# Last modulation unit asked for later, low parts all on VectorE, c spread by TensorE, new order of loads and sums

**Trace summary.** The page is one execution under the profiler, slowest core; times in us unless marked ns, Lnnn a source line. Parts: engine busy times, 40 slices in busy tenths (PEclk is TensorE's granted clock), DMA queues, the critical chain, the costliest instruction groups (busy, mean ns, idle before and its releaser), DMA issues. The chain is left out here.

```text
span 534.5 us, 7848 instructions; the slowest of 8 cores (517.3 to 534.5 us)
## 1 busy us (share of the span) xinstructions
PE 472.3 (88%) x3219; PEld 268.4 (50%) x3219; DVE 285.4 (53%) x585; ACT 152.3 (29%) x358; POOL 58.1 (11%) x27
## 2 busy tenths in 40 slices
PE   5869999979887798999999999999898972999972
PEld 1348873656556533333343455677643742667410
DVE  0299972699998554364655622296734140642303
ACT  2343232333234103322223200512143330323401
POOL 0030003404600000000000010044600000000000
PEclk8779998899979698898888888989999995789998
DMA  8999999992999999999999999999960009999991
GB/s 197 325 339 304 259 320 348 341 329 97 313 300 342 342 343 351 339 344 312 351 348 335 350 337 328 336 335 343 341 217 0 2 1 309 328 334 337 342 357 62
DMA packets 22807, 154.19 MB, mean 288 GB/s; under 512 B 2676, under 2 KB 3756, under 8 KB 4340
## 3 DMA queue, kind: packets, MB, share of 16 engines
q1 hardware_dynamic: 20896, 151.27, 84.0%
q10 hardware_dynamic: 1876, 2.43, 2.4%
HBM read 153.42 MB, written 0.27 MB: 288 GB/s over the span
## 5 line engine op out<-in xcount | busy, mean ns | idle before, releaser
L1256 DVE CUSTOM_DVE_ANT_0 ada_buf<-ada_buf,cact,prm 128x1024 f32<-128x1024 f32 x96 | 130.1, 1394 | 36.1 <-DMA ada_buf<-ada_w 36.1
L942 PE MATMUL psum<-raw,h_f 128*98 128x512 f32 x208 | 105.5, 665 | 0.3 <-ACT h_f L624 0.3
L1452 DVE SCALAR_TENSOR_TENSOR taps<-psum,prm,taps 128x96 f32<-128x96 f32 (+1 forms) x176 | 38.7, 293 | 83.3 <-ACT taps L782 83.3
L942 PEld LDWEIGHTS psum<-raw,h_f 128*98 128x98 f32 x208 | 37.1, 184 | 57.4 <-issue 56.7
L1102 PE MATMUL psum<-raw,h_f 128*64 128x256 f32 x480 | 58.9, 401 | 0.0
L1093 PE MATMUL psum<-raw,h_f 128*32 128x128 f32 x960 | 32.7, 292 | 13.8 <-DMA raw<-w_halves 13.4
L1102 PEld LDWEIGHTS psum<-raw,h_f 128*64 128x64 f32 x480 | 34.7, 144 | 20.0 <-issue 3.8
L782 ACT ACTIVATE taps<-psum,prm 128x96 f32<-128x96 f32 (+1 forms) x88 | 29.5, 415 | 49.7 <-PE psum L1075 33.4
L495 POOL TENSOR_TENSOR diag<-ident,mod 128x512 f32<-128x512 f32 x8 | 10.2, 1281 | 261.5 <-PE psum L886 117.2
L1093 PEld LDWEIGHTS psum<-raw,h_f 128*32 128x32 f32 x960 | 27.5, 117 | 20.9 <-issue 17.6
L477 POOL TENSOR_TENSOR w_lo<-raw,w_hi 128x2048 fp32r<-128x2048 f32 x4 | 21.0, 5255 | 90.5 <-ACT w_hi L552 90.5
(11 more groups left out here) (147 smaller groups left out, 558.8 us busy)
## 6 DMA issues: line engine op xcount, KB each, us to landing
raw<-w_halves SPq DMA_DIRECT2D x94, 1024.0 KB, 27.0
ada_buf<-ada_w SPq DMA_DIRECT2D x48, 1024.0 KB, 20.5
xt<-x_win SPq DMA_DIRECT2D x2, 1024.0 KB, 12.8
bias<-rel_scratch ACTq DMA_DIRECT2D x2, 294.0 KB
cact<-c_row ACTq DMA_DIRECT2D x1, 512.0 KB, 10.5
x<-x_loc ACTq DMA_DIRECT2D x1, 392.0 KB
prm<-params ACTq DMA_DIRECT2D x1, 384.5 KB, 15.5
out<-xn SPq DMA_DIRECT2D x2, 128.0 KB, 2.3
```

The costliest lines, as they stand in the source:

```text
L942: last = M(psum[0:t, bank], h_f[:, k, 0:t], raw_half(h)[:, cols], start=(k == 0), stop=(k == DK - 1))
L1256: op = V.tensor_tensor_reduce(place[:, j], place[:, j], cact[:], 1.0, col("ada_b", mod_at(layer, part, m)), ALU.mult, ALU.add, mod_col(lay ...
L1452: op = V.scalar_tensor_tensor(out=tap, in0=psum[:, TR_AT[c % 2], t_in * j + back:t_in * j + back + t], scalar=col("ff", w), in1=tap, op0=A ...
```

**Old kernel.**

| | us |
|---|---|
| median of 3 runs | 530.71 (529.8 to 532.38) |
| the profiled execution's own time | 536.25 |
| its span on the slowest core | 534.5 (cores 517.3 to 534.5) |
| PE busy / PE weight load / DVE / ACT / POOL | 472.3 / 268.4 / 285.4 / 152.3 / 58.1 |
| large loads and all else moved | 154.19 MB, mean 288 GB/s |
| PE, mean granted clock of this core | 0.896 |

**Computes.**

```python
c_act = silu(c)
for layer in range(2):
    mod = c_act @ ada_w[layer] + ada_b[layer]          # 1024 -> 6 * 1024
    sh1, sc1, g1, sh2, sc2, g2 = split(mod, 6)
    h = rmsnorm(x, norm_g[layer, 0]) * (1 + sc1) + sh1
    y = diff_attention(h, ...) if layer == 0 else conformer_conv(h, ...)
    x = x + g1 * y
    h = rmsnorm(x, norm_g[layer, 1]) * (1 + sc2) + sh2
    a = causal_dwconv(h @ w_up, w_dw) + b_dw           # 1024 -> 2 * 2816, 3 taps
    g, val = split(a, 2)
    x = x + g2 * ((silu(g) * val) @ w_down)            # 2816 -> 1024
out = rmsnorm(x, final_g)
```

**Modification.**

- `load_units(47)` moves from behind up1 chunk 3 to behind up1 chunk 10; units 44 to 46 are summed in rounds 0 to 2 of up1 (before: 44 to 47 in rounds 2 to 5), unit 47 in round 8. The second gate product of the last residual moves into dn1.
- In attention the loads have a new order (weights ahead of some units), and the sums of VectorE too. The low parts of v move from GpSimd to VectorE; the far part of the bias moves from GpSimd to ScalarE, one head at a time.
- c comes in as one row of 4 KB, and TensorE spreads it over the 128 partitions (before: a broadcast load of 512 KB). The parameters come in two parts, and VectorE waits for the first only at unit 0.
- The products for the relative bias follow the sums of squares instead of standing between them.

```diff
@@ -393,43 +397,44 @@
             load_half("k", 1, 1)
             load_units(7)
             load_half("q", 0, 0)
+            load_half("q", 0, 1)
             load_units(8)
-            load_half("q", 0, 1)
+            load_half("q", 1, 0)
             load_units(9)
             load_after("v", 0, 0, ("k", 0, 0))
-            load_half("q", 1, 0)
+            load_half("q", 1, 1)
             load_units(10)
-            load_half("q", 1, 1)
-            load_units(11, 12)
             load_after("v", 0, 1, ("k", 0, 1))
-            load_units(13, 14)
+            load_units(11, 12, 13)
             load_after("v", 1, 0, ("k", 1, 0))
-            load_units(15)
+            load_units(14, 15)
+            load_after("v", 1, 1, ("k", 1, 1))
+            load_units(16)
             load_after("o", 0, 0, ("q", 0, 0))
-            load_units(16, 17)
-            load_after("v", 1, 1, ("k", 1, 1))
+            load_units(17)
+            load_after("o", 1, 0, ("q", 0, 1))
             load_units(18)
-            load_after("o", 1, 0, ("q", 0, 1))
+            load_after("up0", 0, 0, ("v", 0, 0))
             load_units(19)
-            load_after("up0", 0, 0, ("v", 0, 0))
-            load_units(20, 21)
             load_after("o", 0, 1, ("q", 1, 0))
+            load_units(20)
+            load_after("o", 1, 1, ("q", 1, 1))
+            load_units(21)
+            load_after("up0", 0, 1, ("v", 0, 1))
             load_units(22, 23)
-            load_after("o", 1, 1, ("q", 1, 1))
-            load_units(24, 25)
-            load_after("up0", 0, 1, ("v", 0, 1))
-            load_units(26)
+            load_after("up0", 2, 0, ("v", 1, 0))
+            load_units(24)
             sp.wait_ge(logit_mm, 2 * HEADS)
             load_half("up0", 1, 0)
-            load_units(27)
+            load_units(25)
             load_half("up0", 1, 1)
+            load_units(26, 27)
+            load_after("up0", 2, 1, ("v", 1, 1))
             load_units(28)
-            load_after("up0", 2, 0, ("v", 1, 0))
+            load_after("up0", 3, 0, ("v", 1, 1))
             load_units(29)
-            load_after("up0", 2, 1, ("v", 1, 1))
+            load_half("up0", 3, 1)
             load_units(30)
-            load_after("up0", 3, 0, ("v", 1, 1))
-            load_half("up0", 3, 1)
             load_units(31)
             load_half("up0", 4, 0)
             load_half("up0", 4, 1)
@@ -456,8 +461,10 @@
                     load_half(*CHUNKS[n], half)
                 if n <= ATT_CHUNKS + SLOTS + 6:
                     load_units(37 + n - ATT_CHUNKS - SLOTS)
-                if CHUNKS[n][0] == "up1" and CHUNKS[n][1] < 4:
+                if CHUNKS[n][0] == "up1" and CHUNKS[n][1] < 3:
                     load_units(44 + CHUNKS[n][1])
+                if CHUNKS[n] == ("up1", UPS - 1):
+                    load_units(47)
             for half in range(2):
 
@@ -470,20 +477,6 @@
             G = nc.gpsimd
 
             G.memset(ones[:], 1.0).then_inc(setup, 1)
-
-            def lo(h):
-
-                pool.wait_ge(hi_done, pieces_before(h) + 1)
-                G.tensor_tensor(lo_half(h), raw_half(h), f(hi_of(h)[:]), ALU.subtract).then_inc(lo_done, 1)
-
-            def far_bias(half):
...
 
@@ -496,16 +489,7 @@
                                 mod_col(*GATES[g], 4 * half, 4).unsqueeze(2).broadcast_to([P, 4, P]), ALU.mult)\
                  .then_inc(diag_ready, 1)
 
-            far_bias(0)
-            far_bias(1)
-            pool.wait_ge(lo_done, 16)
-            lo(HALF["v", 0, 0])
-            lo(HALF["v", 0, 1])
-            gate_diag(0, 0)
-            lo(HALF["v", 1, 0])
-            lo(HALF["v", 1, 1])
-            gate_diag(0, 1)
-            for g in (1, 2):
+            for g in range(3):
                 gate_diag(g, 0)
                 gate_diag(g, 1)
             for n, m in enumerate(POOL_TILES):
@@ -522,12 +506,8 @@
             A = nc.scalar
             own = Steps()
 
-            act.dma_start(cact[:], c_row[0:1].partition_broadcast(P).rearrange("p o d -> p (o d)")).then_inc(c_in, 16)
-            act.dma_start(prm[:], params).then_inc(prm_in, 16)
-            act.dma_start(onehot[:], consts[0:N_BUCKETS, 0:RELS]).then_inc(consts_in, 16)
-            act.dma_start(tab[:, 0:HEADS], table).then_inc(consts_in, 16)
-            act.dma_start(ident[:], consts[:, RELS:RELS + P]).then_inc(ident_in, 16)
-            act.dma_start(maskt[0:LOCAL], key_mask).then_inc(mask_in, 16)
+            act.dma_start(c_sb[:], c_row).then_inc(c_in, 16)
+            act.dma_start(prm[:, 0:EARLY_COLS], params[:, 0:EARLY_COLS]).then_inc(prm_in, 16)
 
             def load_ln_exp():
                 A.add_instruction(mybir.InstLoadActFuncSet(
@@ -559,24 +539,25 @@
                 A.activation(sm(dst, k, t), sm(ln, k, t), ACT.Exp, scale=-0.5).then_inc(done, 1)
 
 
-            act.wait_ge(c_in, 16)
-            A.activation(cact[:], cact[:], ACT.Silu).then_inc(cact_ready, 1)
+            for half in range(2):
+                act.wait_ge(c_mm, half + 1)
+                A.activation(cact[:, S * half:S * (half + 1)], psum[:, half], ACT.Silu).then_inc(cact_ready, 1)
             load_ln_exp()
+            act.dma_start(onehot[:], consts[0:N_BUCKETS, 0:RELS]).then_inc(consts_in, 16)
+            act.dma_start(tab[:, 0:HEADS], table).then_inc(consts_in, 16)
             act.wait_ge(setup, 3)
             for pair in range(2):
                 act.wait_ge(x_pair_in[pair], 16)
                 for m in (0, 2) if pair == 0 else (4,):
                     A.activation(x_sq[:, m:m + 2].rearrange("p m t -> p (m t)"), xt[:, m:m + 2].rearrange("p m t -> p (m t)"),
                                  ACT.Square).then_inc(squared, 1)
-            act.wait_ge(rel_mm, 1)
-            A.activation(rel_rows[:], psum[0:HEADS, PT_AT, 0:RELS], ACT.Copy).then_inc(rel_read, 1)
-            A.activation(far[0:LOCAL, 0:HEADS], psum[0:LOCAL, PT_AT, RELS:RELS + HEADS], ACT.Copy).then_inc(rel_read, 1)
+            act.dma_start(ident[:], consts[:, RELS:RELS + P]).then_inc(ident_in, 16)
+            act.dma_start(maskt[0:LOCAL], key_mask).then_inc(mask_in, 16)
             act.wait_ge(stat_mm, 1)
             A.activation(rstd[:], psum[:, MOD_AT], ACT.Ln, bias=sm(EPS6), scale=1.0 / D).then_inc(act_step, own.tick())
             act.wait_ge(act_step, own.now())
             A.activation(rstd[:], rstd[:], ACT.Exp, scale=-0.5).then_inc(rstd_ready, 1)
-            act.wait_ge(rel_read, 2)
-            act.dma_start(scratch, rel_rows[:]).then_inc(rel_out, 16)
+            hi(HALF["k", 0, 0])
 
             def tile_high(m):
 
@@ -597,22 +578,39 @@
                               bass.AP(scratch.tensor, RELS * heads * half, [[1, LOCAL], [RELS, heads], [1, NEAR_KEYS]]))\
                    .then_inc(rel_back[half], 16)
 
+            def far_bias(pair):
+
+                act.wait_ge(mask_in, 16)
+                act.wait_ge(rel_read, 2)
+                for m in (2 * pair, 2 * pair + 1):
+                    A.activation(bias[0:LOCAL, m, 0:FAR_KEYS], maskt[0:LOCAL, 0:FAR_KEYS], ACT.Identity,
+                                 bias=far[0:LOCAL, m:m + 1]).then_inc(far_masked, 1)
+
             def tile_of(m):
                 tile_high(m)
                 tile_local(m)
 
-            hi(HALF["k", 0, 0])
             tile_of(0)
+            act.wait_ge(rel_mm, 1)
+            A.activation(rel_rows[:], psum[0:HEADS, PT_AT, 0:RELS], ACT.Copy).then_inc(rel_read, 1)
+            A.activation(far[0:LOCAL, 0:HEADS], psum[0:LOCAL, PT_AT, RELS:RELS + HEADS], ACT.Copy).then_inc(rel_read, 1)
+            act.wait_ge(rel_read, 2)
+            act.dma_start(scratch, rel_rows[:]).then_inc(rel_out, 16)
+            act.dma_start(prm[:, EARLY_COLS:], params[:, EARLY_COLS:]).then_inc(rest_in, 16)
             tile_of(1)
+            hi(HALF["k", 0, 1])
+            far_bias(0)
+            tile_of(2)
             load_bias(0)
-            hi(HALF["k", 0, 1])
-            tile_of(2)
+            far_bias(1)
             tile_of(3)
             act.dma_start(lam_t[:].rearrange("p a d -> p (a d)"), lam.partition_broadcast(P)).then_inc(lam_in, 16)
             hi(HALF["k", 1, 0])
             tile_of(4)
+            far_bias(2)
             tile_of(5)
             load_bias(1)
+            far_bias(3)
             hi(HALF["k", 1, 1])
             tile_of(6)
             tile_of(7)
@@ -788,6 +786,7 @@
             act.dma_start(row_t[0:P:32], rows).then_inc(row_in, 16)
             norm_act(1, ACT.Silu)
             act.wait_ge(tok_in, 16)
+            act.wait_ge(rest_in, 16)
             up_act(0, LOCAL, {2: (1, 0), 5: (1, 1)})
             load_ln_exp()
             gate_evacuate(2, 0)
@@ -847,7 +846,7 @@
                  .then_inc(h_evac, 1)
             load_ln_exp()
             norm_act(3, ACT.Silu)
-            up_act(1, T_LAST, {8: (3, 0)})
+            up_act(1, T_LAST, {10: (3, 0)})
             gate_evacuate(3, 1)
             load_ln_exp()
             norm_act(4, None)
@@ -897,18 +896,23 @@
```

(79 more changed lines are left out.)

**Estimate beforehand.** The prediction took one ordered queue of loads to bound the kernel's end, with PE the bound there after the change. 530.7 less 20 for the queue, less 4 for the start, plus 1 in attention: about 507 us, range 500 to 516.

**Outcome.** The edit saved 5.8% of the run time.

The changed kernel takes 0.9425 of the time of the kernel before (95% interval 0.9326 to 0.9523), which is 500.2 us beside 530.7. The profiled execution took 502.23 us, its span on the slowest core is 500.4 us (cores 490.9 to 500.4). In some executions of the changed kernel one or more pairs of cores ran at a lower granted clock through up0 and dn0 and took some 15 to 25 us longer; they are left out of the ratio, which leaves two executions of the changed kernel (498.58 and 502.23 us) and a wide interval, and where a later number is taken from single cores, it says from which.

What follows compares the result with a forecast made beforehand.

Steps and rivals of the forecast that it cites:

- PE pays 33.5 us at the last weights: End of the kernel before: besides 12.6 us at once, PE was said to pay 33.5 us at the last weights.
- The queue's term: End of kernel: unit 47 asked for later, 44 summed earlier; up1 rounds at 6.4 us, end at 514.4 us, 20 below the span.
- PE becomes the bound of the end: End of kernel: the memory is done first, at 482 us, and PE finishes the up1 rounds at 484 us.
- my 482: End of loads: 27.3 MB still to move at 338 GB/s take 81 us, to 482 us.
- The start, 4 us: Start: no 15.8 us VectorE wait for parameters, no 512 KB broadcast; first weight product 4 us earlier than 32.7 us.
- PE has little idle time behind it: After the first weight product: PE has little idle time, so the start's 4 us count in the total.
- The low parts load VectorE where it is already full: Attention: 21 us of low parts move from GpSimd to VectorE, costing 1 or 2 us of waits; 1 in the sum.
- The way to no gain, 532 us: Attention: low parts and late sums on VectorE hold queue and PE by over 20 us, giving about 532 us.

**Why the prediction was right, and where it was not.**

The main cause is one wait in an ordered queue of loads. Before, every load behind modulation unit 47 stood until VectorE had summed unit 44 in the third round of up1, and the memory was idle for some 38 us. With only this end of the queue changed in the old kernel (unit 47 asked for last, units 44 to 46 summed in the first three rounds, one gate product later) it took 505.7 us beside 528.4, 22.8 us less; with only that put back in the changed kernel it took 516.1 us, and the stretch from the third residual to the last was 116.4 us again instead of 94.7. Whether the place of unit 47 or the earlier sum of unit 44 frees the queue was not separated. The whole change gave 30.5 us by its ratio. The forecast of 507 us had this cause; the time was 500.2, at the low end of 500 to 516. Its terms were 20 us for the queue, 4 for the start and a loss of 1 in attention; measured one after the other they are gains of 22.8, 4.3 and 3 us, each to within 2 to 6 us. The errors of the terms did not cancel: they are the 7 us.

- **"PE pays 33.5 us at the last weights": misread.** That is the length of a transfer's piece in the chain of waits, from the release of its slot to its landing, while PE was mostly busy with earlier chunks (31.8 of the 36 us from 490 to 526 us). PE's own waits for weights in the last stretch of the old kernel were 13.4 us after the gap and 4.1 us at the down products, 17.5 in all in the slowest core. Most of what is left of the 23.5 us that the stretch lost went with the rounds right after the gap, three of which took 7.15 to 7.18 us instead of 5.97, at a granted clock of 0.78 from 452 to 478 us. The sum of the forecast did not use the 33.5.
- **The queue's term was mis-sized by the pace of a round.** I took 6.4 us a round of up1, between 5.97 at clock 1.00 with no transfers and the lower clock seen with transfers elsewhere. The rounds took 5.96 us at clock 1.00 while 338 GB/s were moved. Over 11 rounds that is 4.8 us. The lower clock from 200 to 370 us in the profile of the old kernel (0.87 to 0.92) was no cost of transfers: with the same instructions another execution had 0.97 to 0.99 there at the same GB/s.
- **"PE becomes the bound of the end": right.** The chain that ended last holds no transfer in the last stretch, and the loads are through before 470 us, ahead of my 482.
- **The start, 4 us: right in the total.** The first weight product in core 0 came at 24.2 us instead of 32.7. With the start and the end of the queue changed and attention left as it was, the kernel took 501.3 us beside 505.7 with the end alone, so the start gave 4.3 us; at the second residual it was 2.2 us (320.4 and 322.6). Of the 9.9 us by which the first query product came earlier, the start brought 3.4 (74.1 beside 77.5 us), and the new order of loads and sums in attention the rest.
- **"PE has little idle time behind it", so a lead of PE is kept: this step failed.** The lead of 9.9 us was down to 1.3 at the end of attention. VectorE has the sums of units 24 to 26 ahead of the head normalisation, those units land at 160, 167 and 173 us, and PE stood 13.2 us in one core. That was the wait, but not the bound: with the normalisation moved ahead of the sums the first residual came 16 us earlier (175.0 and 191.0 us, same chip), the second did not (314.3 and 313.4), and cores at a granted clock of 0.96 or more ended at 488 to 492 us with it and at 487 to 489 without. Behind attention the memory, at 1.00 of its share, sets the pace until dn0 is through, in cores at a granted clock of 0.95 or more. With half the bytes of 13 units left out, four cores reached the second residual 4 to 20 us earlier, those first that moved the most GB/s. In cores at a clock of 0.83 PE is the slower of the two (145 us for the stretch instead of 121). PE's near-full rows hid this, as the memory was just as full, and I read only one of the two.
- **"The low parts load VectorE where it is already full", +1 us: wrong in sign.** VectorE was full in part because GpSimd held it up: beside a low part there, a sum of 1.28 us took 5.6. On VectorE itself the low part costs 2.29 us, less than the 4.3 us that each long sum lost; in the same 110 to 150 us VectorE was busy for 34.2 us in core 0, instead of 39.7. The queue stood less, too: 331 to 344 GB/s from 85 to 130 us beside 267 to 307 with attention as before. That is what counted where the memory sets the pace. Up to 190 us the median core moved 325 GB/s beside 310, 2.9 MB more, which at 340 GB/s is an estimated 8 us, and at the second residual it was 7 us ahead (313.4 and 320.4 us, same chip), though both ended attention at 191 us. By the total the kernel with attention as before lies 3 us over the changed one, by ratios whose intervals overlap (0.9451 to 0.9509, and 0.9326 to 0.9523), so how much of the 7 us reaches the slowest core's end is not settled. The new order of loads, the new order of sums and the move of the low parts were not separated.
- **The way to no gain, 532 us, did not come about,** for the same reason: VectorE in attention was relieved, not loaded. That the start's 4 us are found in the total, though the step that should have kept them failed, is in part luck.

**What to carry to other kernels.**

In an ordered queue of loads, a wait for a buffer blocks everything behind it: look in the slices for stretches in which DMA is empty and the engines are busy, find the issue that ended the stretch, and ask for that buffer only after what doesn't need it. A transfer's piece in a chain of waits is the time from its release to its landing, not the time that an engine stood: read the engine's own idle time for that. Before counting a lead won early in a kernel, look at the memory's share of the stretches behind it as well as at the engine's: where both are full, the lead can be gone at the next wait for data, and bytes moved earlier are what stays. An engine that looks full may be held up by another; compare the longest and shortest duration of the same instruction before moving work away from it, or to it.
